# Reordering the small work of ScalarE and VectorE around TensorE at the opening and at three layer boundaries of a two-layer decoder trunk

## The diff under test

The four pieces of `square_stream` for the first norm are put apart: the first ahead of the cast of unit 8, and one more ahead of each of the casts of units 9, 10 and 11, and VectorE takes the reduction over them (`pre_means(0)`) behind unit 10 and no longer behind unit 8. At the start `ones_r`, which TensorE's filler matmuls read, is set by VectorE and no longer by GpSimd; TensorE runs five filler matmuls behind it, where it ran two behind all of GpSimd's constants. At each boundary behind a normed phase, ScalarE squares tokens 128 to 255 of the last block ahead of slot 2, and VectorE takes their scaling and the first update of `h` ahead of slot 2's split. TensorE transposes slots 3 and 4 ahead of the third early unit and no longer behind it, the slots use their accumulator banks in another order, the squares of the stream stand later among ScalarE's casts, and `spread` stands behind the last unit. In the query boundary the copies of slots 6 to 10 move from ScalarE to VectorE. The change adds three filler matmuls and no other arithmetic.

```diff
@@ -303,9 +305,10 @@
 
         EARLY = 3
         SPLIT_TILES = UK * EARLY
-        SLOT_BANK = [4, 5, 6, 4, 5, 6, 7, 4, 5, 6, 7]
-        SLOT_BEFORE = {3: 0, 4: 1, 5: 2, 7: 3, 8: 4, 9: 5, 10: 6}
+        SLOT_BANK = [4, 5, 6, 4, 7, 5, 6, 4, 7, 5, 6]
+        SLOT_BEFORE = {3: 0, 5: 1, 6: 2, 7: 3, 8: 4, 9: 5, 10: 6}
         SLOTS = len(SLOT_BANK)
+        LATE = 2 * EARLY
 
         def slot_half(n):
             return n // EARLY if n < 2 * EARLY else None
@@ -421,7 +424,6 @@
                                base=0, pattern=[[-1, P]], channel_multiplier=1).then_inc(constants, 1)
             pool.affine_select(out=later[:, :], in_=ones[:, :], compare_op=ALU.is_gt, fill=0.0,
                                base=0, pattern=[[-1, P]], channel_multiplier=1).then_inc(constants, 1)
-            pool.tensor_copy(ones_r[:, :], ones[:, :]).then_inc(constants, 1)
             pool.affine_select(out=mask[:, :], in_=mask[:, :], compare_op=ALU.is_gt, fill=0.0,
                                base=0, pattern=[[1, P]], channel_multiplier=-1).then_inc(constants, 1)
 
@@ -561,7 +563,11 @@
 
             def kv_high(tiles):
                 for k in tiles:
-                    act.wait_ge(kv_kept, EARLY + k // UK + 1)
+                    n = EARLY + k // UK
+                    if n < LATE:
+                        act.wait_ge(kv_kept, n + 1)
+                    else:
+                        act.wait_ge(kv_kept_late, n - LATE + 1)
                     act.activation(kv_parts[:, k, HI, :], kv_raw[:, k, LO, :], ACT.Copy,
                                    scale=gains[:, KV_GAIN + k:KV_GAIN + k + 1]).then_inc(kv_hi_ready, 1)
 
@@ -570,7 +576,7 @@
                           ).then_inc(mix_gains_loaded, 16)
             act.preload_act_table_set("gelu_apprx_tanh_and_others")
             def turn_and_split(t, ph):
-                slot_keep(t, (0,))
+                slot_high(t, (2,))
                 units(ph.first, 2, 3)
                 slot_keep(t, (1,))
                 slot_high(t, (3, 4))
@@ -581,21 +587,15 @@
                 slot_keep(t, (4,))
                 units(ph.first, RING, RING + 1)
                 slot_keep(t, (5,))
-                slot_high(t, (7,))
-                slot_keep(t, (6,))
-                slot_high(t, (8,))
+                slot_high(t, (7, 8))
                 units(ph.first, RING + 1, RING + 2)
-                slot_keep(t, (7,))
                 square_stream(t, 0)
-                slot_keep(t, (8,))
+                slot_high(t, (9, 10))
+                units(ph.first, RING + 2, RING + 3)
                 square_stream(t, 1)
-                units(ph.first, RING + 2, RING + 3)
+                units(ph.first, RING + 3, ph.units)
                 square_stream(t, 2)
-                slot_high(t, (9, 10))
                 square_stream(t, 3)
-                slot_keep(t, (9,))
-                units(ph.first, RING + 3, ph.units)
-                slot_keep(t, (10,))
 
 
             def opening_high(u, kk):
@@ -616,7 +616,9 @@
                 x_high(0, range(UK * u, UK * u + UK))
                 if u + 1 < gate_v.units:
                     units(0, u + 1, u + 2)
-            for c in range(NB):
+            square_stream(0, 0)
+            for c in range(1, NB):
+                units(gate_v.unit(1), c - 1, c)
                 square_stream(0, c)
 
 
@@ -636,7 +638,7 @@
 
             U = gate_v.units
             for b in range(1, NB):
-                units(gate_v.unit(b), 0, RING)
+                units(gate_v.unit(b), NB - 1 if b == 1 else 0, RING)
                 gelu_v(b - 1)
                 if b == 2:
                     act.wait_ge(spatial_turned, 1)
@@ -689,7 +691,8 @@
 
                 square(s, LAST, (0,))
                 units(nxt.first, 0, 2)
-                slot_high(s + 1, (0, 1, 2))
+                slot_high(s + 1, (0, 1))
+                slot_keep(s + 1, (0,))
                 square(s, LAST, (1,))
                 turn_and_split(s + 1, nxt)
 
@@ -908,24 +911,30 @@
 
             def turn_and_split(t, ph):
                 update_stream(t - 1, 0, 1)
+                slot_low(t, (2,))
                 units(ph.first, 1, 2)
                 slot_low(t, (3, 4))
                 update_stream(t - 1, 1, 1)
                 units(ph.first, 2, 3)
-                slot_low(t, (5,))
                 update_stream(t - 1, 2, 0)
                 update_stream(t - 1, 2, 1)
-                slot_low(t, (6,))
+                slot_low(t, (5, 6))
+                slot_keep(t, (6,))
                 units(ph.first, 3, RING)
                 update_stream(t - 1, 3, 0)
                 update_stream(t - 1, 3, 1)
-                slot_low(t, (7, 8))
-                units(ph.first, RING, RING + 2)
-                slot_low(t, (9, 10))
+                slot_low(t, (7,))
+                units(ph.first, RING, RING + 1)
+                slot_low(t, (8,))
+                slot_keep(t, (7, 8))
+                units(ph.first, RING + 1, RING + 2)
+                slot_low(t, (9,))
                 units(ph.first, RING + 2, RING + 3)
+                slot_low(t, (10,))
+                units(ph.first, RING + 3, ph.units)
+                slot_keep(t, (9, 10))
                 pre_means(t)
                 pre_diagonals(t)
-                units(ph.first, RING + 3, ph.units)
 
             def copy_row_scale(t):
                 dve.wait_ge(row_spread, t + 1)
@@ -938,6 +947,14 @@
                     dve.scalar_tensor_tensor(out=x_parts[:, k, LO, :], in0=turned(k), scalar=gains[:, c:c + 1],
                                              in1=x_parts[:, k, HI, :].bitcast(F32),
                                              op0=ALU.mult, op1=ALU.subtract).then_inc(x_ready, 1)
+
+            def slot_keep(t, slots):
+                if t == KV_NORM:
+                    for n in slots:
+                        first, w = slot_tiles(n)[0], slot_width(n)
+                        dve.tensor_copy(kv_raw[:, first:first + UK, LO, slot_tokens(n)],
+                                        ps[:, SLOT_BANK[n], 0:UK * w].rearrange("p (k t) -> p k t", k=UK)
+                                        ).then_inc(kv_kept_late, 1)
 
             def slot_low(t, slots):
                 for n in slots:
@@ -958,6 +975,7 @@
                                              in1=kv_parts[:, k, HI, :].bitcast(F32),
                                              op0=ALU.mult, op1=ALU.subtract).then_inc(kv_ready, 1)
 
+            dve.memset(ones_r[:, :].bitcast(F32), 1.0).then_inc(ones_ready, 1)
             link(dve.memset(conv_in[:, :, 0:PAD], 0.0))
             dve.memset(bias_parts[:, :, :].bitcast(F32), 0.0).then_inc(bias_cleared, 1)
             dve.wait_ge(gains_turned, 1)
@@ -982,11 +1000,11 @@
                 if u + 1 < gate_v.units:
                     units(0, u + 1, u + 2)
             U = gate_v.units
-            units(gate_v.unit(1), 0, 1)
+            units(gate_v.unit(1), 0, NB - 1)
             pre_means(0)
-            units(gate_v.unit(1), 1, 2)
+            units(gate_v.unit(1), NB - 1, RING)
             pre_diagonals(0)
-            units(gate_v.unit(1), 2, RING + 2)
+            units(gate_v.unit(1), RING, RING + 2)
             copy_row_scale(0)
             units(gate_v.unit(1), RING + 2, U)
             units(gate_v.unit(2), 0, U)
@@ -1106,7 +1124,7 @@
                 update_stream(s, 0, 0)
                 update_stream(s, 1, 0)
                 units(nxt.first, 0, 1)
-                slot_low(s + 1, (0, 1, 2))
+                slot_low(s + 1, (0, 1))
                 post_norm(s, 1)
                 turn_and_split(s + 1, nxt)
 
@@ -1296,18 +1314,19 @@
                 bank = column_bank(0)
                 pe.wait_ge(evacuated, ph.block0 - 1)
                 for u in range(EARLY):
+                    if u == EARLY - 1:
+                        turn_slots(t, (3,))
+                        pe.wait_ge(evacuated, ph.block0)
+                        turn_slots(t, (4,))
                     pe.wait_ge(unit_hi, ph.first + u + 1)
                     pe.wait_ge(x_ready, x_slot(t, u))
                     early_columns(bank, u, x_parts, 0)
-                turn_slots(t, (3, 4))
                 for u in range(EARLY):
                     pe.wait_ge(unit_split, ph.first + u + 1)
                     pe.wait_ge(x_ready, x_slot(t, EARLY + u))
                     early_columns(bank, u, x_parts, 1)
                     if u == 0:
-                        turn_slots(t, (5,))
-                        pe.wait_ge(evacuated, ph.block0)
-                        turn_slots(t, (6,))
+                        turn_slots(t, (5, 6))
                     if u == 1:
                         turn_slots(t, (7, 8))
                 for u in range(EARLY, ph.units):
@@ -1327,10 +1346,10 @@
                     mm.then_inc(unit_used, 1)
                     if u == EARLY:
                         turn_slots(t, (9, 10))
-                    if u == 6:
-                        if t == KV_NORM:
```

(18 more changed lines are left out.)

## The computation

```python
def rms_norm(x, g):
    ms = jnp.mean(xf * xf, axis=-1, keepdims=True)
    return (xf * lax.rsqrt(ms + EPS) * g.astype(jnp.float32)).astype(x.dtype)

for layer in range(DEPTH):                       # DEPTH = 2
    hn = rms_norm(h, pre_mix_g[layer])
    if layer < N_A:                              # layer 0
        mix = chunked_gmlp(hn, a_w_in[layer], a_v_norm_g[layer],
                           a_w_spatial[layer], a_b_spatial[layer], a_w_out[layer])
    else:                                        # layer 1
        kvn = rms_norm(h, kv_norm_g)             # a second norm of the same h
        k_shared, v_shared = kvn @ w_k, kvn @ w_v
        q = hn @ b_w_q[j]
        mix = stick_breaking_attention(q, k_shared, v_shared) @ b_w_o[j]
    h = h + rms_norm(mix, post_mix_g[layer])
    f = conv_ffn(rms_norm(h, pre_ffn_g[layer]), ffn_w_up[layer],
                 ffn_conv_w[layer], ffn_conv_b[layer], ffn_w_down[layer])
    h = h + rms_norm(f, post_ffn_g[layer])
```

## The kernel as it stood

| quantity | value |
|---|---|
| median of three runs | 2160.09 us |
| the profiled execution, its time and its span | 2159.99 us, 2157.9 us |
| TensorE (PE) matmuls, busy | 2137.7 us (99%) |
| VectorE (DVE), ScalarE (ACT), GpSimd (POOL), busy | 1435.0, 1019.0, 34.6 us |
| DMA | 406.26 MB, mean 188 GB/s |
| PE waited before early columns (L1285) for the low part of x | 3.7 us in 3 waits |
| PE waited before early columns (L1285) for a weight's high part | 1.2 us in 3 waits |
| PE waited in the first phase (L1368) for a weight's low part | 3.0 us in 1 wait |
| PE waited for the first constants (GpSimd, `mask`, L425) | 2.7 us in 1 wait |
| PE waited before transposes (L1449) for the updated `h` | 1.3 us in 3 waits |
| PE waited in the query phase (L1321) for a weight's low part | 1.0 us in 1 wait |

### Its profile

How to read it: one execution, slowest core, us unless ns; L and a number is a source line. 1 busy time by engine, 2 the same in 40 slices (tenths; PEclk the granted TensorE clock), 3 DMA queues, 4 the chain that set the end, 5 groups by cost and what they waited for, 6 DMA issues and landing times.

```text
span 2157.9 us, 32189 instructions
## 1 busy us (share of the span) xinstructions
PE 2137.7 (99%) x11311; PEld 1832.1 (85%) x11311; DVE 1435.0 (67%) x1759; ACT 1019.0 (47%) x1173; POOL 34.6 (2%) x56
## 2 busy tenths in 40 slices
PE   8999999999999999999999999999999999999998
PEld 7888888888888888888888888888888888888887
DVE  5477578777787874444765675577777878774444
ACT  5444464444444444443644574454444444444442
POOL 2010000000000000000000000000000000000000
PEclk9999999999999999999999999999999999999999
DMA  8665556665666666656556544656666666566664
GB/s 271 187 187 175 183 171 198 188 188 180 201 188 190 189 196 207 193 184 195 168 189 191 175 153 160 203 165 190 187 181 199 189 189 190 176 221 196 193 193 151
DMA packets 209341, 406.26 MB, mean 188 GB/s; under 512 B 12592, under 2 KB 14736, under 8 KB 208624
## 3 DMA queue, kind: packets, MB, share of 16 engines
q1 hardware_dynamic: 207904, 398.51, 60.0%
q0 software_dynamic: 1312, 6.69, 0.9%
q10 hardware_dynamic: 48, 0.02, 0.0%
HBM read 403.06 MB, written 2.10 MB: 188 GB/s over the span
## 4 chain that ended last, share of the span: by engine, by line
PE 97%; ACT 1%; DVE 1%; issue 1%; POOL 0%; DVEq 0%; POOLq 0%; ACTq 0%
PE ps L1354 36%; PE ps L1357 18%; PE ps L1368 13%; PE ps L1369 13%; PE ps L1370 13%; PE ps L1321 1%; PE ps L1324 1%; PE ps L1285 0%; ACT junk L535 0%; PE ps L1449 0%; PE ps L1538 0%; PE ps L1605 0%; PE ps L1576 0%; PE ps L1476 0%; DVE x_parts L948 0%
## 5 line engine op out<-in xcount | busy, mean ns | idle before, releaser
L835 DVE TENSOR_TENSOR w_lo<-raw,w_hi 128x1024 fp32r<-128x1024 f32 x750 | 912.9, 1223 | 654.6 <-ACT w_hi L497 649.4
L497 ACT CAST w_hi<-raw 128x1024 fp32r<-128x1024 f32 x750 | 783.6, 1051 | 951.5 <-PE ps L1357 526.0
L1354 PE MATMUL ps<-x_parts,w_hi 128*128 128x512 f32 x3136 | 1089.0, 394 | 0.0
L1357 PE MATMUL ps<-x_parts,w_lo 128*128 128x256 f32 x3136 | 869.7, 277 | 0.0
L1354 PEld LDWEIGHTS ps<-x_parts,w_hi 128*128 128x128 f32 x3136 | 588.1, 188 | 137.6
L1357 PEld LDWEIGHTS ps<-x_parts,w_lo 128*128 128x128 f32 x3136 | 588.7, 188 | 0.0
L1368 PE MATMUL ps<-w_hi,g_parts 128*128 128x512 f32 x704 | 274.0, 389 | 0.0
L1370 PE MATMUL ps<-w_hi,g_parts 128*128 128x512 f32 x704 | 273.9, 389 | 0.0
L1369 PE MATMUL ps<-w_lo,g_parts 128*128 128x512 f32 x704 | 273.9, 389 | 0.0
L1368 PEld LDWEIGHTS ps<-w_hi,g_parts 128*128 128x128 f32 x704 | 132.1, 188 | 27.7
L1370 PEld LDWEIGHTS ps<-w_hi,g_parts 128*128 128x128 f32 x704 | 132.1, 188 | 27.3
(11 more groups left out here) (169 smaller groups left out, 1723.3 us busy)
## 6 DMA issues: line engine op xcount, KB each, us to landing
raw<-in_ffn_w_up SPq DMA_DIRECT2D x352, 512.0 KB, 3.7
raw<-in_ffn_w_down SPq DMA_DIRECT2D x176, 512.0 KB, 4.7
raw<-in_a_w_in SPq DMA_DIRECT2D x62, 512.0 KB, 4.3
raw<-in_a_w_out SPq DMA_DIRECT2D x32, 512.0 KB, 4.7
raw<-in_b_w_q SPq DMA_DIRECT2D x32, 512.0 KB, 4.6
raw<-in_w_k SPq DMA_DIRECT2D x32, 512.0 KB, 4.7
raw<-in_w_v SPq DMA_DIRECT2D x32, 512.0 KB, 4.6
raw<-in_b_w_o SPq DMA_DIRECT2D x32, 512.0 KB, 4.5
```

The costliest lines, as they stand in the source:

```text
L497: act.copy(w_hi[:, slot, :, :], raw[:, slot, :, :]).then_inc(unit_hi, 1)
L835: dve.tensor_tensor(w_lo[:, slot, :, :], raw[:, slot, :, :], w_hi[:, slot, :, :].bitcast(F32), ALU.subtract).then_inc(unit_split, 1)
L1354: pe.matmul(ps[:, bank + m, :], w_hi[:, slot, kk, m * P:(m + 1) * P], src[:, kt, :, :].rearrange("p a t -> p (a t)"), start=first, stop=False,
L1357: mm = pe.matmul(ps[:, bank + m, 0:T], w_lo[:, slot, kk, m * P:(m + 1) * P], src[:, kt, HI, :], start=False, stop=last, skip_group_check=True)
```

## On the chip

Run time stayed within half a per cent, down by 0.42%.

The kernel after the change takes 2150.68 us, the median of six runs (2150.50 to 2152.46), against 2160.31 us before, the median of six runs on the same chip. The ratio is 0.9958, with a 95% interval of 0.9948 to 0.9968: 9.6 us less. The profiled execution after the change took 2152.46 us and is the slowest of the six, so its opening may show more waiting than the others have.

What follows compares the result with a forecast made beforehand. TensorE was taken to bound the kernel, busy 2137.7 of 2157.9 us. Gains of 3.0 + 1.7 + 0.5 + 1.0 + 1.0 + 2.0 = 9.2 us, less 0.4, gave 2151.3 us, range 2149.0 to 2154.8.

Steps and rivals of the forecast that it cites:

- the opening: Start of the kernel: closed wait 3.0 us, half clock 1.7, earlier fillers 0.5, less 0.4 for late weights; 4.8 us in all.
- the boundaries: Behind `a_out`, behind `b_out` and at the query boundary: 1.0, 1.0 and 2.0 us less; 4.0 us in all.
- The clock: Opening, behind the wait for unit 8: without the gap, 3.4 us at half clock should go, worth 1.7 us.
- The earlier fillers: Very start of the kernel: filler matmuls run some 1.5 us earlier, put at 0.5 us.
- Late weights: Opening: 0.4 us taken off the gain for weights that land late under the opening's DMA load.
- a plain boundary: Boundaries behind `a_out` and behind `b_out`: 1.0 us gained at each.
- The step that failed: Behind `a_out`: earlier square of tokens 128 to 255 shortens the 1.23 us wait by about 0.4; wait for `h` goes.
- The query boundary: TensorE idles 1.8 and 1.5 us there; moved copies and squares free ScalarE, worth 2.0 us.
- The prediction's strongest way to a slower kernel: VectorE limits at boundaries, late weights keep the opening's gap and low clock: 2161 us; chance of slower 0.02.

## Review

### Why the prediction was right, and where its steps were off

The prediction said 2151.3 us, 8.8 less than before; the kernel takes 2150.7, which is 9.6 less. That the total came out this close is partly luck, as two misses offset each other: the opening gave 4.3 us and not 4.8, the boundaries 5.3 us and not 4.0.

**Main cause, first half: the opening.** Four pieces of squares, 5.6 us of ScalarE's time in one row, stood ahead of unit 8's cast, so TensorE stood idle for 3.0 us at 33 us and then ran at half clock (1.2 of 2.4 GHz) for 3.4 us. With one piece ahead of each cast, unit 8 is cast at 30.6 instead of 33.7 us, the wait is gone and the granted clock stays at 1.00. With the opening's edits alone the kernel took 2155.8 us against 2160.1.

**The clock.** The prediction took 1.7 us off for the half clock. With the wait kept but filled with twelve dummy matmuls, the kernel took 2158.4 us, 1.7 less than before (the interval includes no gain). The trace is sharper: 16 matmuls ran in the 3.4 us where 8 had run, and from the first start behind the wait to the ninth it took 1.94 us instead of 3.47. So the mechanism was right, and the term measures 1.5 us. The Trainium skill's page "TensorE: Matmul & The Clock Gate" (section "Wait — 56ns, not 53.3ns?") gives the distance of back-to-back starts for 512 columns as 426.7 ns cold and 215.7 ns warm. This trace agrees at the cold end (0.43 us) and shows 0.23 us at the warm end, a little more than the page.

**The earlier fillers** at the start were put at 0.5 us. Without them the kernel with the opening's edits took 2156.5 instead of 2155.8 us; 0.6 us is within the scatter of the runs, so the term is plausible and not shown. In the profiled execution after the change, TensorE waited 1.0 us for a slice of the input at 9 us, so part of an earlier start can be lost to the first loads.

**Late weights: the term of 0.4 us was too small, and its mechanism was incomplete.** The prediction took off 0.4 us for weights that land late, as if TensorE waited for them. In the profiled execution TensorE lost 1.15 us at 43.6 us (0.55 us with the opening's edits alone) in another way. GpSimd's 1 MB gain load shares the DMA with the weights, and the cast of unit 10 had to wait 1.9 us for its data. Unit 11's cast moved back with it, and so did GpSimd's masking, which waits for a sum that the change put behind unit 10's split. Unit 11's split started at 40.54 us, 0.11 us behind the start of GpSimd's masking (40.43 to 42.43). The split took 2.98 us instead of 1.22. At its usual length it would have ended at 41.8, ahead of TensorE's need at 42.4 (43.57 - 1.15). With the gain load moved behind the masking, unit 11's split started ahead of the masking and took 1.22 us, TensorE's wait for it was gone, and the kernel took 2150.0 us, all five runs within 0.2 us. That is 0.7 us less than after the change, but measured on another occasion and with overlapping intervals. That TensorE's wait needs both, late weights and the masking, follows from this arithmetic; the masking was not moved by itself.

The Trainium skill's page "SBUF — State Buffer" (section "Summary: rules for kernel authors") says that when VectorE's operation has two SBUF inputs while GpSimd's reads SBUF, the one issued second fully blocks until the first is done. By that rule the split, issued at 40.54, would wait until 42.43 and end at 43.65; it ended at 43.52. With the opening's edits alone the masking ended at 40.80, so the rule gives 40.80 + 1.22 = 42.02, and the trace 41.88. The traces agree to 0.14 us.

The Trainium skill's page "DMA: Bandwidth & Descriptors" (section "Queues, rings and completion order") says that each DMA engine goes round between the queues that have work. The traces fit: with the gain load beside them the loads of units 10 and 11 took 11.6 and 11.0 us, and 10.2 and 8.3 with it moved away. No run here shows the order of service itself.

**Main cause, second half: the boundaries.** By the trace, from the last piece of the opening to the end, the kernel takes 2092.6 us after the change and 2098.0 before, so the three boundaries give 5.3 to 5.4 us. With their edits alone the kernel took 2154.8 against 2160.1 us. At each of them the wait ahead of the second half's first columns fell from 1.23 to 0.47 us, as TensorE turns slots 3 and 4 ahead of the third early unit and no longer behind it; at the query boundary a wait of 1.02 us for a late weight went as well. At a plain boundary TensorE waited 0.33 + 1.23 + 0.43 us before the change and 0.41 + 0.47 us after it; at the query boundary 0.59 + 1.23 + 0.44 + 1.02 us before and 0.40 + 0.47 us after. From the transposes of one boundary to those of the next, the times fall by 1.2 and 2.8 us (291.27 to 1025.74 against 289.11 to 1022.36, then to 1414.64 against 1408.46), and the last boundary gives 1.3 (to the end of the span).

**The step that failed** is the prediction's account of the plain boundary: that the earlier square of tokens 128 to 255 on ScalarE by itself shortens the 1.23 us wait by 0.4, and that the earlier updates take away the wait for `h`. With only the square, the scaling and the first update moved ahead of slot 2, the kernel took 2161.8 us against 2160.2, the wait stayed at 1.23 us and the one ahead of the third early unit grew from 0.33 to 0.93. The wait for `h` of 0.43 us, later in the boundary, did go, but one of 0.41 us stands now ahead of slots 3 and 4. By the trace, what makes the earlier update pay is that TensorE turns slots 3 and 4 ahead of that unit: their scaling on ScalarE and their split on VectorE then run while TensorE does the third unit, and the wait falls by 0.76 us. (The new order wasn't run without the earlier square, nor apart from the banks and the later squares of the stream.) The prediction listed neither this order nor the bank change that allows it as a cause, and so priced a plain boundary at 1.0 instead of 1.2 to 1.3 us.

**The query boundary** was priced at 2.0 and gave 2.8 us. Its idle time fell by 2.4 us, as all of the 1.5 us in its second window went. The rows before show the chain behind the wait of 1.02 us:

```profile
1044.12 1.03 PE L1449 MATMUL ps<-ident,h 128*128 128x128 f32 x8
1048.00 1.56 ACT L551 ACTIVATE x_parts<-ps,gains 128x256 fp32r<-128x256 f32 x4
1048.88 1.66 DVE L948 SCALAR_TENSOR_TENSOR x_parts<-ps,gains,x_parts 128x256 fp32r<-128x256 f32 x4 [3.46 <-ACT x_parts L551]
...
1050.42 0.28 PE L1324 MATMUL ps<-x_parts,w_lo 128*128 128x256 f32 x1
1051.72 0.50 PE L1321 MATMUL ps<-x_parts,w_hi 128*128 128x512 f32 x1 [1.02 <-DVE w_lo L835]
1052.06 0.27 PE L1324 MATMUL ps<-x_parts,w_lo 128*128 128x256 f32 x1
```

ScalarE scaled slots 9 and 10 only 3.9 us behind the start of their transposes: squares took 2.5 us of that, a cast 0.9 and a copy 0.5. VectorE sat idle for the scaling and split the next weight behind it, and TensorE waited for that weight. After the change the scaling starts at 1039.86, 0.6 us behind its transposes (1039.23). Of that chain the squares were thus the largest part; the copies, which VectorE took over at about 0.7 us each, were not tried by themselves.

The other 0.4 us is in how a wait is counted. A listed wait begins at the modelled end of the matmul before it, but matmuls in a row start before that end. From 1050.42 to 1052.06 two starts took 1.64 us, where they take 0.35 in the rows around: the wait listed as 1.02 us cost 1.3. That is 0.3 of the 0.4 us; the waits of the first window, which fell by 1.4 us as listed and by 1.5 from start to start, make the rest.

**The prediction's strongest way to a slower kernel did not come.** VectorE was named as the next limit. In the 29 us of the query boundary it is busier, 26.7 us against 21.8, but its copies fell where TensorE wasn't waiting for it.

### What to carry to other kernels

When one engine holds the rest, look for the few places where it waits, and there at the order of the helpers' queues: work that nobody waits for, such as partial sums for a later norm, goes between the casts and never in one row ahead of them. When a result is made earlier, check that its consumer's program order also asks for it earlier; alone, the earlier square here made the kernel no faster. And price a wait of TensorE with the slow clock behind it: here 3.0 us of idle time brought another 1.5 us at half clock.

### What the runs showed of the hardware that was not expected

- A wait of 3.0 us was followed by half clock for 3.4 us, and by none when dummy matmuls filled it; waits of up to 1.23 us at the boundaries were followed by none (granted clock 1.00 in those windows).
- A VectorE subtraction of 128 x 1024 takes 1.22 us alone and 2.13 to 2.98 us when it starts within 1 us behind GpSimd's masking of 2.0 us; the two diagonals took 2.23 us beside the masking and 0.47 us without.
- With a 1 MB load moved back by some 14 us (27.4 to 40.9 us), five runs lay within 0.2 us, where six runs without that edit, on another occasion, spread over 2.0 us; the median was 0.7 us lower.
